# Attention sums chained through the head groups

### What does this kernel compute?

```python
for g, (window, dilation) in enumerate(ATT_PATTERNS):   # (128,1), (512,4), (2048,16)
    o_g, lse_g = dilated_window_attention(aq[:, :, g], ak[:, :, g], av[:, :, g], window, dilation)
    outs.append(o_g)
    lses.append(lse_g)
wts = jax.nn.softmax(jnp.stack(lses, axis=0), axis=0)
o = jnp.einsum('gbsh,gbshd->bshd', wts.astype(dt), jnp.stack(outs, axis=0))
```

### Which lines change?

The second group's steps load, ahead of their evacuation, the rows that the first group wrote for the same queries into the same `ut` buffer, and VectorE's evacuation becomes an addition in place instead of a copy. The sums are written back to the same rows, so there is one set of rows. The last group loads one set, and GpSimd's addition is gone; VectorE waits for the load itself.

```diff
                         ev += [(s, "S", q), (s + 0.5, "ex", q), (s + 1.8, "mk", q), (s + 4.5, "U", q), (s + 5.1, "ut", q)]
+                        if g == 1:
+                            ev += [(s - 5.0, "ut_in", q)]
                         if g == 0:
-                            ev += [(s - (14.0 if j == 0 else 7.5), "mg_in", j), (s + 3.5, "mg", j), (s + 5.6, "ob", j), (s + 9.5, "ob_tr", j), (s + 9.9, "ob_cp", j)]
+                            ev += [(s - (14.0 if j == 0 else 7.5), "mg_in", j), (s + 5.6, "ob", j), (s + 9.5, "ob_tr", j), (s + 9.9, "ob_cp", j)]
...
-        self.scr = nc.dram_tensor("scr_att", [2, TOK, 528], F32, kind="Internal").ap()
+        self.scr = nc.dram_tensor("scr_att", [TOK, 528], F32, kind="Internal").ap()
...
-        mg0 = tile("mg_0", [128, 2, 528], F32)
+        mg0 = tile("mg_0", [128, 528], F32)
...
         if what == "ut" and i < 2 * NT:
             for pr in range(2):
+                u = k.ut[i % 2][:, 2 * pr:2 * pr + 2, 0:129]
                 dve.wait_ge(k.b_U, 2 * i + pr + 1)
-                if pr == 0 and i >= 2:
-                    dve.wait_ge(k.b_out[i % 2], 16 * (i // 2))
                 if i == 0 and pr == 0:
                     dve.wait_ge(k.c_memset, 5)
-                dve.tensor_copy(out=k.ut[i % 2][:, 2 * pr:2 * pr + 2, 0:129], in_=hv(k.po[pr][:], 2, 256)[:, :, 0:129]).then_inc(k.b_ut, 1)
+                if i < NT:
+                    if pr == 0 and i >= 2:
+                        dve.wait_ge(k.b_out[i % 2], 16 * (i // 2))
+                    dve.tensor_copy(out=u, in_=hv(k.po[pr][:], 2, 256)[:, :, 0:129]).then_inc(k.b_ut, 1)
+                else:
+
+                    if pr == 0:
+                        dve.wait_ge(k.b_uin[i % 2], 16 * ((i - NT) // 2 + 1))
+                    dve.tensor_tensor(out=u, in0=hv(k.po[pr][:], 2, 256)[:, :, 0:129], in1=u, op=ALU.add).then_inc(k.b_ut, 1)
         if what == "ut" and i >= 2 * NT:
 
             j = i - 2 * NT
-            dve.wait_ge(k.m_sum, j + 1)
+            dve.wait_ge(k.m_in[j % 2], 16 * (j // 2 + 1))
...
-        if what == "mg":
-            mg = k.mg[i % 2]
-            pool.wait_ge(k.m_in[i % 2], 16 * (i // 2 + 1))
-            pool.tensor_tensor(out=mg[:, 0, :], in0=mg[:, 0, :], in1=mg[:, 1, :], op=ALU.add).then_inc(k.m_sum, 1)
...
             sp.wait_ge(k.b_ut, 2 * i + 2)
-            sp.dma_start(out=k.scr[st["g"] - 1, b0:b0 + 127 * d + 1:d, :],
+            sp.dma_start(out=k.scr[b0:b0 + 127 * d + 1:d, :],
                          in_=k.ut[i % 2][:].rearrange("p h w -> p (h w)")).then_inc(k.b_out[i % 2], 16)
+        if what == "ut_in":
+            st = ATT.steps[step_of(i)]
+            b0, d = st["base"] - TOK, st["d"]
+            if i == NT:
+                sp.wait_ge(k.b_out[(i + 1) % 2], 16 * (NT // 2))
+            sp.wait_ge(k.b_out[i % 2], 16 * (i // 2))
+            sp.dma_start(out=k.ut[i % 2][:].rearrange("p h w -> p (h w)"),
+                         in_=k.scr[b0:b0 + 127 * d + 1:d, :]).then_inc(k.b_uin[i % 2], 16)
         if what == "mg_in":
...
-            sp.dma_start(out=k.mg[i % 2][:], in_=k.scr[:, i * 128:(i + 1) * 128, :].transpose([1, 0, 2])).then_inc(k.m_in[i % 2], 16)
+            sp.dma_start(out=k.mg[i % 2][:], in_=k.scr[i * 128:(i + 1) * 128, :]).then_inc(k.m_in[i % 2], 16)
```

More of the change, by code:

```diff
@@ L410, in tiles @@
         self.wao_t = tile("wao_t", [128, 4, 1024], BF16)
-        mg1 = tile("mg_1", [128, 2, 528], F32)
+        mg1 = tile("mg_1", [128, 528], F32)
         self.mg = [mg0, mg1]
@@ L549, in sems @@
         self.b_ut = s("b_ut")
+        self.b_uin = [s("b_uin%d" % i) for i in range(2)]
         self.b_out = [s("b_out%d" % i) for i in range(2)]
         self.m_in = [s("m_in%d" % i) for i in range(2)]
-        self.m_sum = s("m_sum")
         self.m_rl = s("m_rl")
@@ L1241, in dve_program @@
             for pr in range(2):
+                u = k.ut[i % 2][:, 2 * pr:2 * pr + 2, 0:129]
                 dve.wait_ge(k.b_U, 2 * i + pr + 1)
-                if pr == 0 and i >= 2:
-                    dve.wait_ge(k.b_out[i % 2], 16 * (i // 2))
                 if i == 0 and pr == 0:
                     dve.wait_ge(k.c_memset, 5)
-                dve.tensor_copy(out=k.ut[i % 2][:, 2 * pr:2 * pr + 2, 0:129], in_=hv(k.po[pr][:], 2, 256)[:, :, 0:129]).then_inc(k.b_ut, 1)
+                if i < NT:
[6 more added lines that the diff above has]
+                    dve.tensor_tensor(out=u, in0=hv(k.po[pr][:], 2, 256)[:, :, 0:129], in1=u, op=ALU.add).then_inc(k.b_ut, 1)
         if what == "ut" and i >= 2 * NT:
             j = i - 2 * NT
-            dve.wait_ge(k.m_sum, j + 1)
+            dve.wait_ge(k.m_in[j % 2], 16 * (j // 2 + 1))
             for pr in range(2):
                 dve.wait_ge(k.b_U, 2 * i + pr + 1)
-                u = hv(k.mg[j % 2][:, 0, :], 4, 132)[:, 2 * pr:2 * pr + 2, 0:129]
+                u = hv(k.mg[j % 2][:], 4, 132)[:, 2 * pr:2 * pr + 2, 0:129]
                 dve.tensor_tensor(out=u, in0=hv(k.po[pr][:], 2, 256)[:, :, 0:129], in1=u, op=ALU.add).then_inc(k.b_ut, 1)
         if what == "ob":
-            u = hv(k.mg[i % 2][:, 0, :], 4, 132)
+            u = hv(k.mg[i % 2][:], 4, 132)
             dve.wait_ge(k.b_ut, 2 * (2 * NT + i) + 2)
```

### Where does the old version spend its time?

The page is one execution under the profiler, slowest core; times in us unless marked ns, Lnnn a source line. Parts: engine busy times, 40 slices in busy tenths (PEclk is TensorE's granted clock), DMA queues, the critical chain, the costliest instruction groups (busy, mean ns, idle before and its releaser), DMA issues.

```text
span 1685.1 us, 29454 instructions; the slowest of 8 cores (1672.8 to 1685.1 us)
## 1 busy us (share of the span) xinstructions
PE 1521.6 (90%) x8410; PEld 787.8 (47%) x8576; DVE 807.5 (48%) x1344; ACT 638.5 (38%) x1994; POOL 844.0 (50%) x847
## 2 busy tenths in 40 slices
PE   2999999958998899878779998978999999999997
PEld 1555555535665555444434444434444444444443
DVE  1566656637777777788832332321130220302553
ACT  1554565535656566644512222223203013022222
POOL 2566666646776777877831121225406225044443
PEclk8999999979999999999979999999999999999999
DMA  8572111191111611456485112064702320200221
GB/s 163 118 178 85 36 61 48 33 149 50 42 53 49 121 52 55 99 122 140 106 136 122 38 26 56 8 105 90 119 0 51 51 50 8 43 13 10 71 71 76
DMA packets 93804, 122.29 MB, mean 73 GB/s; under 512 B 13776, under 2 KB 73040, under 8 KB 93648
## 3 DMA queue, kind: packets, MB, share of 16 engines
q0 software_dynamic: 45808, 48.93, 19.7%
q1 hardware_dynamic: 47840, 71.46, 13.6%
HBM read 150.16 MB, written 19.14 MB: 100 GB/s over the span
## 4 chain that ended last, share of the span: by engine, by line
PE 78%; DVE 6%; issue 6%; DMA 6%; POOL 2%; ACT 1%; SPq 0%; DVEq 0%; ACTq 0%; POOLq 0%
PE pz L634 46%; PE ps L634 22%; PE pt L639 4%; DMA sb_wb<-w_in 3%; DVE sb_qkf L1234 2%; DMA sb_x_own_rows<-x_own 2%; PE po L634 2%; DVE sb_tB L1208 1%; PE ps L807 1%; DMA sb_oTg<-scr_o 1%; PE ps L652 1%; ACT sb_E L1067 1%; DVE sb_E L1239 0%; DVE sb_tA L1206 0%; PE po L824 0%
## 5 line engine op out<-in xcount | busy, mean ns | idle before, releaser
L634 PE MATMUL pz<-sb_wb,sb_hT_own 128*128 128x512 bf16 x1605 | 389.4, 385 | 3.6
L1382 POOL TENSOR_TENSOR sb_aT<-sb_rl 128x512 bf16<-128x512 f32 x128 | 132.8, 1040 | 248.7 <-ACT sb_rl L973 248.6
L634 PEld LDWEIGHTS pz<-sb_wb,sb_hT_own 128*128 128x128 bf16 x1664 | 177.8, 113 | 139.8 <-issue 8.1
L1477 POOL TENSOR_TENSOR sb_tA<-sb_tA,sb_tB 128x512 f32<-128x512 f32 x117 | 174.4, 1491 | 124.0 <-DVE sb_tB L1208 110.9
L634 PE MATMUL ps<-sb_wdn,sb_aT 128*128 128x512 bf16 x1003 | 222.7, 379 | 1.1
L634 PE MATMUL pz<-sb_actT,sb_wu 128*128 128x512 bf16 x1004 | 222.3, 381 | 1.0
L973 ACT ACTIVATE sb_rl<-pz 128x512 f32<-128x512 f32 x128 | 76.4, 597 | 310.5 <-PE pz L634 303.8
L1301 DVE TENSOR_TENSOR sb_x_t<-ps,sb_x_t 128x512 f32<-128x512 f32 x64 | 44.1, 691 | 277.8 <-PE ps L634 277.6
L634 PE MATMUL pz<-sb_wb,sb_hT_pre 128*128 128x512 bf16 x576 | 145.7, 395 | 30.5 <-DMA sb_wb<-w_in 29.7
L634 PEld LDWEIGHTS pz<-sb_actT,sb_wu 128*128 128x128 bf16 x1024 | 100.3, 98 | 121.2 <-issue 1.8
L634 PEld LDWEIGHTS ps<-sb_wdn,sb_aT 128*128 128x128 bf16 x1024 | 99.4, 98 | 117.7
(11 more groups left out here) (171 smaller groups left out, 2352.3 us busy)
## 6 DMA issues: line engine op xcount, KB each, us to landing
sb_wb<-w_in POOLq DMA_DIRECT2D x15, 1024.0 KB, 20.3
sb_tab<-atabs SPq DMA_DIRECT2D x69, 128.0 KB, 2.6
scr_att<-sb_ut SPq DMA_DIRECT2D x32, 264.0 KB, 2.1
sb_mg<-scr_att SPq DMA_DIRECT2D x16, 528.0 KB, 4.0
sb_xt<-x_pre SPq DMA_DIRECT2D x16, 512.0 KB, 7.8
sb_xt<-x_own SPq DMA_DIRECT2D x16, 512.0 KB, 3.7
sb_wu<-w_up POOLq DMA_DIRECT2D x8, 1024.0 KB, 13.0
sb_wdn<-w_down POOLq DMA_DIRECT2D x8, 1024.0 KB, 17.6
```

The lines of the kernel that those rows point to most:

```text
L634: ins = pe.matmul(out, l, r, start=(i == 0), stop=(i == n - 1))
L1382: pool.tensor_tensor(out=k.aT[:, j, tg * 512:(tg + 1) * 512], in0=k.rl1[u % 2][:], in1=k.rl1[u % 2][:], op=ALU.mult).then_inc(k.e_aT, 1)
L1477: pool.tensor_tensor(out=k.tA[i % 3][:], in0=k.tA[i % 3][:], in1=k.tB[i % 3][:], op=ALU.add).then_inc(k.b_add, 1)
```

### How long did it take before?

| what | before |
|---|---|
| time, median of 3 runs | 1687.66 us |
| the profiled execution's time | 1686.2 us |
| its span on the slowest core | 1685.1 us |
| PE busy | 1521.6 us (90%) |
| DVE busy | 807.5 us (48%) |
| POOL busy | 844.0 us (50%) |
| chain that ended last: PE / DVE / POOL | 78% / 6% / 2% |
| DVE busy of 50 us, from 630 / 730 / 780 us | 38.31 / 44.45 / 46.07 |
| POOL busy of the same 50 us | 38.90 / 36.23 / 43.57 |
| PE busy of the same 50 us | 45.83 / 36.38 / 40.16 |
| write of one step's sums, 264 KB, to landing | 2.1 us (longest 8.3) |
| load of two sets of rows, 528 KB, to landing | 4.0 us (longest 9.1) |

### Did it help?

New time over old: 0.9928, so faster.

The changed kernel takes 1673.95 us (median of 5 runs) against 1687.33 us of the kernel before beside it. The ratio is 0.9928, with a 95% interval of 0.9915 to 0.9941, so it is some 12 us faster. (Runs in which one die of the chip ran at a lower clock are left out of every ratio here, which is why a median can lie apart from its ratio, and the profile of such a run is read on a core of the other die.)

What follows compares the result with a forecast made beforehand. VectorE, its scalings of q and k held up by GpSimd, was taken to set the last group's steps. Scalings 10 us plus group's end 2, less 2 at the switch, gave 10 us: 1677.5 us, between 1665 and 1689.

Steps and rivals of the forecast that it cites:

- The limit in the last group: Last head group, 715 to 865 us: no engine a plain limit; VectorE's scalings, held up by GpSimd, set the steps.
- The gain on the scalings: Last group: some five held scalings lose the merge addition's 1.31 us and the rest of the stretch shrinks, 10 us.
- Two microseconds more at the end of the group: End of the last group, where VectorE waits for the merge sum itself: 2 us more gained.
- The evacuation by addition costs VectorE nothing: Second group: an addition from PSUM takes 416 ns where the copy took 420, so VectorE does no more work.
- The read-back is hidden except at the switch between the groups: Second group's new row loads, 264 KB a step: waits hidden, save perhaps about 2 us at the switch between groups.
- TensorE's stages behind move up whole: TensorE's stages behind the last group should move up whole; no separate size given.
- The way to the other side: Scalings meet GpSimd's other operations instead; read-back at the switch waits for write and read, 8 us each: 1692 us; no own chance.

### Why was the prediction right?

The prediction was a gain of about 10 us, to 1677.5 us; 1673.95 us was measured, 12 us faster by the ratio. The main cause is shown: GpSimd's merge addition, one in each step of the last head group, held up VectorE's scalings of q and k, most of all in steps that also issue a weight load. With that addition alone put back, on data that nothing reads, the changed kernel took 1687.3 us (ratio 1.0009 to the kernel before); with it alone taken out of the kernel before, the ratio was 0.9908; with an operation of nearly the same length in its place that only writes SBUF, the scalings stayed at 677 ns and the ratio at 0.9944. In that last case 9.2 of the 14.7 us that the change takes off the last group were kept; the other 5.4 go with GpSimd's occupied time.

Point by point:

- **The limit in the last group is VectorE held up by GpSimd.** Right. It was read from one long record, a scaling of 4.21 us that ended half a microsecond after a run of GpSimd's operations, and from the mean of that group of instructions, 1284 ns against 750 in the stage that has no merge addition. After the change the same 28 scalings average some 744 ns, and the record in the like step is 0.88 us.
- **The gain on the scalings, put at 10 us.** The mechanism was right, the term too small. The difference of the means gave 15 us, and it was cut down by taking each of some five held scalings to lose only the addition's own 1.31 us, with the rest left to a guess. Five of the 28 were above 2 us indeed, but the one of 4.21 us lost nearly its whole hold, down to 0.88, though the table product and the rotary sum still come behind it. By the means, 28 scalings x (1284 - 744) ns are 15.1 us.
- **TensorE behind a held scaling.** The sum had no term for it. While a scaling was held for 4.14 us, TensorE stood idle for 3.02 us, then worked at a granted clock of 0.50 (1.2 GHz), and VectorE waited 1.56 us for exponentials. Four such waits went down to 0.18 us each, 5.0 us in all. This is read from the rows; no run sets the clock's part apart.
- **Two microseconds more at the end of the group, where VectorE waited for the merge sum itself.** Too large. That wait was 2.73 us; a wait of 2.05 us for TensorE's product stands in its place, so some 0.7 us came of it: TensorE had to wait for GpSimd's mask, which stands behind the issue of four weight loads (2.92 us).
- **The evacuation by addition costs VectorE nothing.** Right: 422 ns against 420.
- **The read-back is hidden except at the switch between the groups, put at 2 us.** Right on average, 2.2 us, but it ranges from 0.3 to 5.2 over the cores. The load waits for the first group's last write to land, and three weight loads of 1 MB are on their way when that write starts: on the worst core 8.5 us passed from the write's issue to the read's.
- **TensorE's stages behind move up whole.** Right: from the last merge evacuation to the end it takes 807.0 us before and 807.7 after, averaged over the eight cores.
- **The way to the other side, 1692 us.** It adds up only if the 12 us of gain are kept (1687.7 - 12 + 16), which that case denied; without them it is some 1704 us. The wait at the switch came to 5.2 us at most, not 16.
- **What was not foreseen:** the division after the merge, which also reads two operands from SBUF, now meets GpSimd more often: 907 ns on average where it was 752, which gives back 0.16 us a step, 2.3 us in all.

The last group as a whole went from 158.1 to 143.5 us on average over the cores, 14.7 us less, where 12 were put before the switch. The total is nearer than its terms, and that is in part luck: too little for the scalings and nothing for TensorE stand against too much for the end of the group and nothing for the division.

The Trainium skill, page "SBUF — State Buffer", section "Who interferes with whom", has it that a VectorE instruction with two SBUF inputs contends with a GpSimd instruction that reads SBUF, not with one that only writes it. The traces here agree: 1365 ns for a scaling on core 0 with the reading addition in GpSimd's order, 677 with the clearing, and 676 to 678 in the last group, on core 0 of every run, for the products that have one operand in PSUM.

### What carries over to other kernels?

An engine that shows no wait may still be held up: compare one instruction's mean duration between stages, and look at the longest records, before trusting a busy share. See to it that the two windows hold the same instructions. What an operation on GpSimd cost here was less its own length (1.31 us) than what it did to VectorE instructions with two SBUF operands that came while it ran (4.21 us for one of 0.68), and what the hold then did to TensorE's clock. The addition came for nothing where VectorE evacuates PSUM anyway and one operand is in PSUM (422 ns against 420). And what is taken out shifts everything behind it, so expect part of the gain to be given back at the next such meeting (here the division).

### What did the runs show that was not expected?

In the kernel before, a held scaling did not always go ahead after the operation that it met: at 772.86 it waited out three of GpSimd's in a row (1.31, 0.72 and 1.25 us), and with the addition put back on spare data the same pattern returned, 4.22 us. Other scalings went ahead right behind the addition, as this one of the kernel before, and the table product behind it grew from 0.72 to 1.19 us:

```profile
802.42 2.21 DVE L1234 TENSOR_TENSOR sb_qkf<-sb_tA,sb_rs 128x512 bf16<-128x512 f32 x1
802.76 1.31 POOL L1485 TENSOR_TENSOR sb_mg<-sb_mg 128x528 f32<-128x528 f32 x1
804.02 1.19 POOL L1474 TENSOR_TENSOR sb_cg<-sb_tab,sb_kgs 128x256 f32<-128x256 f32 x1
```

The Trainium skill, page "SBUF — State Buffer", section "SBUF: two separate sides", has it that whichever of two such instructions starts first gets the shared ports for the whole instruction, and the other is blocked. In the traces here a scaling that began inside the addition agrees: at 793.76 it took 1.31 us and ended 0.54 us after the addition that ran from 793.23 to 794.53. Others do not: by its record the scaling at 772.86 began 0.45 us ahead of the addition, and it still waited, for a run of three.

Without the addition, a scaling that began at the same point behind a weight load's issue took 0.88 us, and GpSimd's table product grew from 0.72 to 1.00. Yet one long hold is left on every core: the scaling of 2.99 us ahead of the group's first evacuation, which waited out a table product, a rotary sum and another table product (0.74, 1.27 and 0.72 us). So the merge addition is not the only operation that can hold a scaling. Why a scaling found no gap in one run of operations and went first in another was not tried, and stays open.
